# The z projection of the state-space part, moved from ahead of the scan into its slots

**Profile.** How to read it: one execution, slowest core, us unless ns; L and a number is a source line. 1 busy time by engine, 2 the same in 40 slices (tenths; PEclk the granted TensorE clock), 3 DMA queues, 4 the chain that set the end, 5 groups by cost and what they waited for, 6 DMA issues and landing times.

```text
span 1615.7 us, 25691 instructions; the slowest of 8 cores (1605.3 to 1615.7 us)
## 1 busy us (share of the span) xinstructions
PE 1409.0 (87%) x8866; PEld 735.8 (46%) x8866; DVE 661.7 (41%) x1311; ACT 647.3 (40%) x1460; POOL 205.3 (13%) x202
## 2 busy tenths in 40 slices
PE   3689999999977888698888997798668999999997
PEld 3344444444434454444444445445443444444444
DVE  2411112111466564756665328715855221221124
ACT  2811111100666465536776146536737111111035
POOL 1110111110112120211111102004000000000000
PEclk9799999999988999899999999999988999999998
DMA  9939766695476861353333512010404333334503
GB/s 227 150 40 126 104 92 91 82 114 54 46 89 84 126 105 27 51 66 47 47 47 53 73 32 41 2 27 1 54 1 53 50 51 49 43 33 49 54 1 157
DMA packets 186706, 106.61 MB, mean 66 GB/s; under 512 B 77629, under 2 KB 183382, under 8 KB 186582
## 3 DMA queue, kind: packets, MB, share of 16 engines
q0 software_dynamic: 172320, 85.24, 42.3%
q1 hardware_dynamic: 14262, 19.73, 3.8%
HBM read 179.70 MB, written 10.49 MB: 118 GB/s over the span
## 4 chain that ended last, share of the span: by engine, by line
PE 70%; DVE 10%; ACT 7%; issue 7%; DMA 4%; SPq 1%; POOL 1%; DVEq 0%; ACTq 0%; POOLq 0%
PE PS L491 64%; DVE SB L1366 2%; DMA SB<-ffn_w_in 2%; ACT SB L1027 2%; DMA SB<-xin 2%; DVE SB L1377 2%; DVE SB L1405 1%; PE PS L507 1%; PE PS L761 1%; DMA y<-SB 1%; DVE SB L1159 1%; DVE SB L1281 1%; SPq L1640 1%; POOL SB L1567 1%; ACT SB L961 1%
## 5 line engine op out<-in xcount | busy, mean ns | idle before, releaser
L491 PE MATMUL PS<-SB 128*128 128x512 bf16 (+4 forms) x6140 | 1161.9, 348 | 60.1 <-DVE SB L1425 14.5
L491 PEld LDWEIGHTS PS<-SB 128*128 128x128 bf16 x6140 | 540.9, 100 | 654.1 <-issue 102.0
L1172 DVE TENSOR_TENSOR SB<-SB,PS 128x512 bf16<-128x512 f32 x132 | 90.5, 687 | 371.8 <-PE PS L491 363.4
L919 ACT ACTIVATE SB<-PS 128x512 f32<-128x512 f32 x132 | 78.5, 597 | 376.6 <-PE PS L491 376.5
L1165 DVE SCALAR_TENSOR_TENSOR SB<-PS,SB 128x512 f32<-128x512 f32 x96 | 71.7, 751 | 212.8 <-PE PS L491 212.8
L1027 ACT ACTIVATE SB<-PS,SB 128x128 f32<-128x128 f32 x384 | 108.4, 374 | 29.3 <-DVE SB L1405 25.5
L893 ACT ACTIVATE SB<-SB 128x512 bf16<-128x512 f32 x96 | 53.3, 618 | 160.9 <-DVE SB L1165 160.9
L1540 POOL DMA_DIRECT2D SB<-ffn_w_in x44 | 38.7, 885 | 466.5 <-PE PS L491 364.2
L1405 DVE TENSOR_TENSOR SB<-SB 128x512 bf16<-128x512 f32 x96 | 66.8, 706 | 20.8 <-ACT SB L1027 20.0
L1159 DVE TENSOR_TENSOR SB<-SB 128x512 f32<-128x512 f32 x96 | 60.8, 687 | 28.0 <-ACT SB L899 27.7
L1540 POOL DMA_DIRECT2D SB<-w_in x52 | 46.2, 898 | 188.2 <-PE PS L491 188.2
(11 more groups left out here) (149 smaller groups left out, 1148.4 us busy)
## 6 DMA issues: line engine op xcount, KB each, us to landing
SB<-ffn_w_in POOLq DMA_DIRECT2D x44, 512.0 KB, 8.2
SB<-w_mod POOLq DMA_DIRECT2D x18, 1024.0 KB, 13.5
SB<-ffn_w_out POOLq DMA_DIRECT2D x16, 704.0 KB, 8.4
SB<-w_in POOLq DMA_DIRECT2D x16, 512.0 KB, 8.0
SB<-w_in POOLq DMA_DIRECT2D x8, 1024.0 KB, 9.6
SB<-w_out POOLq DMA_DIRECT2D x8, 1024.0 KB, 9.7
SB<-xin SPq DMA_DIRECT2D x12, 512.0 KB, 20.2
SB<-w_in POOLq DMA_DIRECT2D x24, 256.0 KB, 6.5
```

The costliest lines, as they stand in the source:

```text
L491: ins = e.matmul(out, lhsT, rhs, start=(i == 0), stop=(i == last))
L919: e.activation(tmp[n % 3], banks.of("g", i, b, jj, t), AF.Silu).then_inc(*inc("sgt", i, b, jj, t))
L1172: e.tensor_tensor(actT[:, 2 * b + jj, t * 512:(t + 1) * 512], tmp[n % 3], banks.of("u", i, b, jj, t), ALU.mult).then_inc(*inc("actT", i, b ...
```

**Starting point.**

- time, median of 3 runs: 1619.45 us (1614.5 to 1791.91)
- profiled execution: its time, its span: 1617.26 us, 1615.7 us
- spans of the 8 cores: 1605.3 to 1615.7 us
- busy share PE, DVE, ACT, POOL: 87%, 41%, 40%, 13%
- chain that ended last: PE, DVE, ACT: 70%, 10%, 7%
- PE, DVE, ACT busy in 1089 to 1105 us (z and transposes, latents, second group): 16.0, 2.1, 6.9 us of 16
- PE, DVE, ACT busy in 1105 to 1166 us (most of the scan after it): 43.6, 49.3, 43.4 us of 61

**Computes.**

```python
q, k, v, r, af, ab, z, xbc, dtf, dtb = jnp.split(h @ lw['w_in'], split_idx, axis=-1)
...
xbc = jax.nn.silu(_dwconv_grid(xbc, lw['conv_w'], lw['conv_b'], rows))
xs, bm, cm = jnp.split(xbc, [SSD_INNER, SSD_INNER + SSD_BC], axis=-1)
...
y_f, ss_f = _ssd_scan(xs, dt_f, a_f, bm, cm, ssd_h0[:, 0])
y_b, ss_b = _ssd_scan(flip(xs), flip(dt_b), a_b, flip(bm), flip(cm), ssd_h0[:, 1])
y = y_f + flip(y_b) + xs.astype(f32) * lw['d_skip'].astype(f32)[:, None]
y = _rmsnorm(y.reshape(b, l, SSD_INNER).astype(h.dtype) * jax.nn.silu(z), lw['ssd_norm_w'])
```

**Modification.** z is projected in the slots of the scan, one chunk per slot, behind the broadcasts of that slot: for the latents in slots 0 to 3 and 9, 11, 13, 15, for the context in 0, 1, 4 and 6. ScalarE copies each chunk from PSUM to SBUF without silu. Two slots after the last chunk of a half, it applies silu in place to all chunks of that half. The gating on VectorE waits for that second signal.

```diff
+            def z_slot(self, c):
+                own = self.NCK // 2
+                return c if c < own else max(2 * own, self.nstep + 1) + 2 * (c - own)
+            def z_half(self, ui):
+                own = self.NCK // 2
+                return [c for first in (0, own) if self.z_slot(first + own - 1) + 2 == ui for c in range(first, first + own)]
...
-                e.wait_ge(*slots.landed(("Z", w, g)))
-                sZ = slots.of(("Z", w, g), 8, 512)
                 for c in range(NCK):
-                    bz = begin("bz", w, g, c)
-                    acc(bz, [(hT[:, k, M.chunk(c)], sZ[:, k, :]) for k in range(8)]).then_inc(*inc("f_bz", w, g, c))
...
+                def z_chunk(c):
+                    sZ = slots.of(("Z", w, g), 8, 512)
+                    bz = begin("bz", w, g, c, bank=(6 if c < NCK // 2 else next_misc()))
+                    acc(bz, [(hT[:, k, M.chunk(c)], sZ[:, k, :]) for k in range(8)]).then_inc(*inc("f_bz", w, g, c))
+
+                e.wait_ge(*slots.landed(("Z", w, g)))
                 st_A(M.units[0])
                 st_A(M.units[1])
                 for ui, u in enumerate(M.units):
...
                     if ui + 2 < len(M.units):
                         st_A(M.units[ui + 2])
+                    for c_ in range(NCK):
+                        if M.z_slot(c_) == ui:
+                            z_chunk(c_)
...
                 for c in range(NCK):
-                    e.wait_ge(*at("f_bz", w, g, c))
-                    e.activation(M.zs(g, c), f256(banks.of("bz", w, g, c)), AF.Silu).then_inc(*inc("zs", w, g, c))
...
                     if ui < M.nstep:
                         store_states(ui)
+                    for c in range(NCK):
+                        if M.z_slot(c) == ui:
+                            e.wait_ge(*at("f_bz", w, g, c))
+                            e.copy(M.zs(g, c), f256(banks.of("bz", w, g, c))).then_inc(*inc("zs", w, g, c))
+                    for c in M.z_half(ui):
+                        e.wait_ge(*at("zs", w, g, c))
+                        e.activation(M.zs(g, c), M.zs(g, c), AF.Silu).then_inc(*inc("zs", w, g, c, 1))
...
-                    e.wait_ge(*at("zs", w, g, c))
+                    e.wait_ge(*at("zs", w, g, c, 1))
                     e.tensor_tensor(f256(M.yz[g][:, c, :]), f256(t), M.zs(g, c), ALU.mult).then_inc(*inc("yz", w, g, c))
```

**After the run.** New time over old: 1.035, so slower.

With the change the kernel takes 1674.29 us (median of 4 runs), the kernel before beside it 1618.84 us (also 4 runs); the ratio is 1.035, with a 95% interval of 1.0324 to 1.0377. The time moved by 55 us the way the prediction said, three times as far as its 17 us, and out of its range. Times are medians over all runs of a kernel; leaving out the slow runs, in which the cores of a die ran at a lower clock, moves none of them by more than 1.1 us.

What follows compares the result with a forecast made beforehand. TensorE was taken to bound the stretch ahead of each scan, VectorE and ScalarE the scan. Context groups: 12 us added against 6 saved; latents: 15.5 against 13; about 17 us slower, 1634 us from 1617, range 1612 to 1650 us.

Steps and rivals of the forecast that it cites:

- the front: Ahead of the scans: 1.72 us per chunk out, about 1 us per group back; saves 38 us in all.
- silu halves: In the scan: two table loads and two or four silus per half; 6 us per context group, 7.5 per latent group.
- order: the copies' wait: In the scan: ScalarE's copy, ahead of the next slot's exps, waits for TensorE's z; 28 us over all groups.
- z in the scans besides: TensorE's own time for z in the scan slots: given no price, as VectorE and ScalarE bound the scan.
- the slack of a slot: In the scan: hides about one us of the 3.7 to 4.7 us of each silu half.
- the latents' first four slots: Slots 0 to 3 of a latent scan: copy, exps and multiplication in sequence, 1.5 us more each, written as 5 us.
- later latent slots: Latent slots after 0 to 3: VectorE has combines to do during the copies' wait; 3 us per group.

**Why the prediction was right in direction and wrong in size.**

**The main cause.** The kernel got 55 us slower because z and its silu make the four scans 93.5 us longer, where the front saves 39. The 93.5 us are three parts of about equal size. First, order: ScalarE's copy of a chunk stands ahead of the next slot's exps and waits for TensorE's product; it stood idle 88.7 us in front of 24 copies. With the copies one slot later, and nothing else changed, the kernel took 1642.14 us, 32 us less. Second, silu in halves: two table loads of 1.28 us and two or four silus in a scan that needs exps all the time. With z ahead of the scan as before and only the halves moved into it, the kernel took 1648.41 us, 31 us more than the kernel before; with the change and silu left out it took 1641.2 us, 33 us less than with the change. With the copies later and silu left out it took 1610.59 us, 64 us less, so the two add. Third, what stays even then: the scans are 28 us longer than before (257.9 against 229.8 us), by the trace because TensorE hasn't the time free that z takes. The first two and the size of the third are shown by runs; the reason of the third is read from the trace alone.

| part | forecast | measured |
|---|---|---|
| ahead of the scans | −38 us | −39 us (50.3 to 11.3 us) |
| silu halves | +27 us | +31 to +33 us |
| order: the copies' wait | +28 us | +32 us came back with the copies one slot later |
| z in the scans besides | nothing | +28 us (257.9 against 229.8 us) |
| together | +17 us | +55 us |

**Right: the front.** That 1.72 us per chunk comes off the front, less about 1 us per group for a wait that z had covered, was worth 38 us by forecast, 39 measured.

**Nearly right: the silu halves.** The terms were right, the loads took 1.28 us each. The forecast let the slack of a slot hide about one us of each of the 8 halves; of 34 us of silus and loads, 31 showed. (Its own terms give 5.4 us for a context group, where it wrote 6.) That TensorE's clock also drops behind ScalarE's stop was not in it: in the first context scan TensorE stood 3.37 us, and at a granted clock of 0.51 of full speed the next product took 3.14 us, not 1.67.

**Near in sum, not in detail: the order.** The forecast saw that the copy would wait for the product and hold up the exps behind it, and gave that 28 us; with the copies one slot later 32 us came back. That is a lower bound, as those copies still waited 26.5 us in all. Its parts came out less well. It priced the wait at 1.5 us in each of the latents' first four slots (and wrote 5 us for the four, where its terms give 6). Such a slot grew by 1.74 us, from 3.37 to 5.11, but that the two are close is partly luck: with the copies later it still took 4.27 to 4.70 us. In the later latent slots VectorE's combines were to cover all but 3 us per group; there four chunks, two slots apart, took 19.13 us from the first to the last, where with the copies later they took 14.14, 5 us less.

**Wrong: TensorE's time for z in the scans, put at nothing.** This is the step that failed. The forecast took the scan to be bound by VectorE and ScalarE, and so gave z's product no price of its own there, only the copy's wait for it. With that wait mended and silu left out, the scans were still 28 us longer than in the kernel before. In four slots of the latents TensorE had been busy for 10.69 of 13.96 us, nearly as long as VectorE (11.28); with z it was busy for 17.29 of 17.94 us. The trace of the kernel before already gave this: four products are 6.9 us, and 3.3 us were free. In the short context slots the copies' remaining wait has a part in it too, ScalarE's time for the copies may have one, and how the 28 us divide is open. The parts that the forecast did price come to 24 to 26 us slower at their measured sizes, where it said 17; that alone would have stayed inside its range.

**What a table switch costs.** In the run with z ahead a cast ended at 1002.45, the load began at 1002.48 and took 1283 ns, as every load here did, and silu began at 1003.77. The Trainium skill's page "ScalarE: Activation LUTs", section "What ACT_TABLE_LOAD costs", gives 1283 ns for a load and about 1380 ns for a drain, 2.66 us for every switch to a different set. The trace agrees with the first and shows no gap for the second. By that sum of the Trainium skill, as an estimate, 16 switches would be 43 us, more than the 31 to 33 us that loads and silus cost together; the measurement decides. The same page of the Trainium skill, section "Table sets: the hidden batching unit", says that copies are in every set. The trace agrees: copies and casts between exps bring no load, and with a copy in silu's place the 16 loads were gone.

**What to carry to other kernels.**

A product moved into the slots of a pipelined loop is only free if two things hold. Its engine must have the time free in just those slots: here four products of 1.72 us met 3.3 us, although VectorE was the busier engine. And its consumer must never stand ahead of ready work on another engine: here putting the copy behind the next slot's exps, not in the slot that issues the product, was worth 32 us. Price an activation from another table, in a loop whose engine is needed every slot, with both loads and no slack. When a move costs more than expected, undo the order and the extra work in separate kernels, and then together: if the two savings add, they are two costs, and what is left over is a third to look for.

**What the runs showed of the hardware that was not expected.**

A stall of ScalarE can be paid for twice: with the silu halves in the scans TensorE's granted clock was 0.81 and 0.80 in the context scans even where z was projected ahead (0.90 and 0.94 before), 0.83 and 0.76 with the whole change, 0.84 and 0.82 with only the copies later, and 0.94 and 0.93 with the copies later and silu left out. In the first context scan of the change TensorE waited 3.37 us for ScalarE, and the next product ran at 0.51, 1.2 GHz, and took 3.14 us, where another took 1.67 us at 1.00, 2.4 GHz. How much of the 31 to 33 us of the silu halves is the clock alone was not measured by itself.
